# Later loads of router tables and norm rows, and a first weight chunk split in two halves

### What is the reference?

```python
def gated_mixer(x, w_in, rel_bias, ...):
    proj = x @ w_in                       # 1024 x 5376
    q, k, v, u, g = jnp.split(proj, list(SPLIT_POINTS), axis=-1)
    ...  # attention with rel_bias for q, k, v; GLU, convolution of width 31, LayerNorm, swish for u
    merged = gates[:, :, 0] * attn_branch + gates[:, :, 1] * conv_branch
    return merged @ w_o

def reference(...):
    h = gated_mixer(x, ...)
    x = layer_norm(ALPHA * x + h, ln_mix_g, ln_mix_b)
    m = grouped_moe(x, router_w, w_gu, w_dn)   # softmax router, best group, two experts in it
    return layer_norm(ALPHA * x + m, ln_ffn_g, ln_ffn_b)
```

### What was edited?

GpSimd issues the seven loads of the router's tables and norm rows after the loads of the expanded bias tables. Chunk 0 is fetched by two DMAs, each of four k slices (`FRONT = KT // 2`), with a semaphore of its own for the front half. ScalarE and VectorE split the front half behind the fourth k slice of x, and the back half behind the eighth. Step 0 on TensorE begins on the front half and waits for the back half at k = 4.

```diff
             pool.dma_start(relb[0:NBUCKET], rel_bias).then_inc(tab_in, 16)
-            pool.dma_start(upper, c_square[1]).then_inc(small_in, 16)
-            ...   # iota, cst, spair, rw, lnm x2: the same lines as below
             pool.wait_ge(gt_sb, NG)
             ...
                     pool.dma_start(bm12[:, g - 1, a], ...).then_inc(bm_in, 16)
+            pool.dma_start(upper, c_square[1]).then_inc(small_in, 16)
+            pool.dma_start(iota, c_square[2]).then_inc(small_in, 16)
+            pool.dma_start(cst, c_square[3, :, 0:96]).then_inc(small_in, 16)
+            pool.dma_start(spair, c_square[4, 0:2 * HPG, :].rearrange("(h m) c -> h m c", m=2)).then_inc(small_in, 16)
+            pool.dma_start(rw, router_w.rearrange("(k p) e -> p k e", p=P)).then_inc(small_in, 16)
+            for j, v in enumerate((ln_mix_g, ln_mix_b)):
+                pool.dma_start(lnm[:, j], bass.AP(v.tensor, 0, [[0, P], [1, D]])).then_inc(ln_in, 16)

 # SyncE, chunk n
-                sp.dma_start(in_tiles(raw_m[n % RM], n), mixer_source(n)).then_inc(raw_in[n % RM], 16)
+                dst, src = in_tiles(raw_m[n % RM], n), mixer_source(n)
+                if n == 0:
+                    sp.dma_start(dst[:, 0:FRONT], src[:, 0:FRONT]).then_inc(front_in, 16)
+                    dst, src = dst[:, FRONT:], src[:, FRONT:]
+                sp.dma_start(dst, src).then_inc(raw_in[n % RM], 16)

 # TensorE, step s
-                if first:
+                if s == 0:
+                    pe.wait_ge(front_lo, 1)
+                elif first:
                     pe.wait_ge(lo_ready, n + 1)
 ...
                         if s == 0:
+                            if k == FRONT:
+                                pe.wait_ge(lo_ready, 1)
                             pe.wait_ge(xl_ready, k + 1)

 # ScalarE
+            cut_at = FRONT * CC
             for k in range(KT):
                 act.wait_ge(xT_done, k + 1)
                 act.activation(xh[:, k], ps[:, k], ACT.Copy).then_inc(xh_ready, 1)
-                if k == 4:
-                    cut(0)
+                if k == FRONT - 1:
+                    act.wait_ge(front_in, 16)
+                    act.activation(hi_m[0][:, 0:cut_at], raw_m[0][:, 0:cut_at], ACT.Copy).then_inc(front_hi, 1)
+            act.wait_ge(raw_in[0], 16)
+            act.activation(hi_m[0][:, cut_at:], raw_m[0][:, cut_at:], ACT.Copy).then_inc(hi_ready, 1)

 # VectorE
-                if k == 4:
-                    cut(0)
+                if k == FRONT - 1:
+                    dve.wait_ge(front_hi, 1)
+                    dve.tensor_tensor(lo_m[0][:, 0:cut_at], raw_m[0][:, 0:cut_at], hi_m[0][:, 0:cut_at].bitcast(F32),
+                                      ALU.subtract).then_inc(front_lo, 1)
+            dve.wait_ge(hi_ready, 1)
+            dve.tensor_tensor(lo_m[0][:, cut_at:], raw_m[0][:, cut_at:], hi_m[0][:, cut_at:].bitcast(F32),
+                              ALU.subtract).then_inc(lo_ready, 1)
```

More of the change, by code:

```diff
@@ L55 @@
 HALF = P // 2
+FRONT = KT // 2
 LARGE_AT = (0, 1, 3, 4, 6, 7, 9, 10, 11, 12)
@@ L271, in build @@
         raw_in = [sem(f"raw_in{s}") for s in range(RE)]
+        front_in, front_hi, front_lo = sem("front_in"), sem("front_hi"), sem("front_lo")
         hi_ready, lo_ready = sem("hi_ready"), sem("lo_ready")
```

### Where does the old version spend its time?

The page is one execution under the profiler, slowest core; times in us unless marked ns, Lnnn a source line. Parts: engine busy times, 40 slices in busy tenths (PEclk is TensorE's granted clock), DMA queues, the critical chain, the costliest instruction groups (busy, mean ns, idle before and its releaser), DMA issues.

```text
span 1100.5 us, 11943 instructions
## 1 busy us (share of the span) xinstructions
PE 960.0 (87%) x4398; PEld 773.9 (70%) x4398; DVE 833.2 (76%) x752; ACT 625.5 (57%) x548; POOL 160.7 (15%) x95
## 2 busy tenths in 40 slices
PE   3999999999999996569999999998999999988630
PEld 3788797978778785458777877776878886656420
DVE  3289837374773857678989988988899988989848
ACT  3223515153463324146878787878777778988722
POOL 3110000000000012050020211201120001133414
PEclk7999999999999996689999999999999999999865
DMA  8552212122232357259999999999999999999141
GB/s 272 154 174 80 77 39 71 44 72 82 77 115 77 134 230 287 90 198 346 382 383 381 389 404 381 382 389 406 374 381 384 375 380 395 391 390 385 46 160 77
DMA packets 71570, 271.09 MB, mean 246 GB/s; under 512 B 6823, under 2 KB 28331, under 8 KB 53600
## 3 DMA queue, kind: packets, MB, share of 16 engines
q1 hardware_dynamic: 64352, 252.72, 60.8%
q0 software_dynamic: 7168, 17.68, 4.7%
HBM read 265.07 MB, written 13.69 MB: 253 GB/s over the span
## 4 chain that ended last, share of the span: by engine, by line
PE 63%; DVE 21%; ACT 6%; issue 5%; DMA 3%; SPq 0%; DVEq 0%; ACTq 0%; POOLq 0%
PE ps L833 21%; PE ps L866 10%; PE ps L573 9%; PE ps L574 8%; PE ps L575 8%; DVE lo_m L1345 6%; DVE lo_e L1345 4%; ACT hi_m L1043 2%; DMA raw_m<-in_w_in 2%; PE ps L805 1%; ACT hi_e L1043 1%; DVE ot L1315 1%; PE ps L598 1%; DVE he L1549 1%; DVE stats L1327 1%
## 5 line engine op out<-in xcount | busy, mean ns | idle before, releaser
L1345 DVE TENSOR_TENSOR lo_m<-raw_e,hi_m 128x2048 fp32r<-128x2048 f32 x102 | 231.8, 2287 | 40.7 <-ACT hi_m L1043 40.4
L1043 ACT ACTIVATE hi_m<-raw_e 128x2048 fp32r<-128x2048 f32 x102 | 194.5, 1915 | 57.8 <-PE ps L833 40.8
L1345 DVE TENSOR_TENSOR lo_e<-raw_e,hi_e 128x2048 fp32r<-128x2048 f32 x51 | 116.6, 2286 | 13.3 <-ACT hi_e L1043 12.0
L573 PE MATMUL ps<-xh,hi_m 128*128 128x512 f32 x288 | 116.9, 406 | 10.2 <-DVE lo_m L1146 10.2
L1146 DVE TENSOR_TENSOR lo_m<-raw_m,hi_m 128x2048 fp32r<-128x2048 f32 x28 | 64.1, 2291 | 66.9 <-ACT hi_m L908 66.8
L574 PE MATMUL ps<-xl,hi_m 128*128 128x512 f32 x288 | 114.4, 397 | 0.0
L575 PE MATMUL ps<-xh,lo_m 128*128 128x512 f32 x288 | 113.9, 395 | 0.0
L1043 ACT ACTIVATE hi_e<-raw_e 128x2048 fp32r<-128x2048 f32 x51 | 97.7, 1915 | 27.3 <-PE ps L833 15.8
L833 PE MATMUL ps<-hi_m,xeh 128*128 128x512 f32 x344 | 98.3, 408 | 10.2 <-DVE lo_m L1345 5.9
L833 PE MATMUL ps<-lo_m,xeh 128*128 128x512 f32 x344 | 94.0, 396 | 0.0
L833 PEld LDWEIGHTS ps<-hi_m,xeh 128*128 128x128 f32 x344 | 63.4, 192 | 35.1 <-DVE lo_m L1345 20.4
(11 more groups left out here) (290 smaller groups left out, 1779.1 us busy)
## 6 DMA issues: line engine op xcount, KB each, us to landing
raw_e<-in_expert_w_gate_up SPq DMA_DIRECT2D x85, 1024.0 KB, 7.1
raw_e<-in_expert_w_down SPq DMA_DIRECT2D x68, 1024.0 KB, 7.7
raw_m<-in_expert_w_gate_up SPq DMA_DIRECT2D x51, 1024.0 KB, 7.3
raw_m<-in_w_in SPq DMA_DIRECT2D x21, 1024.0 KB, 5.2
raw_m<-in_w_o SPq DMA_DIRECT2D x4, 1024.0 KB, 4.9
yt<-yd SPq DMA_DIRECT2D x4, 1024.0 KB, 8.0
gtab<-grow POOLq DMA_DIRECT2D x3, 768.0 KB, 9.4
xt<-in_x SPq DMA_DIRECT2D x4, 512.0 KB, 6.6
```

The costliest lines, as they stand in the source:

```text
L573: pe.matmul(dst, a, c, start=first, stop=False)
L1043: act.activation(hi_e[q % HE], raw_e[q % RE], ACT.Copy).then_inc(hi_ready, 1)
L1345: dve.tensor_tensor(lo_e[q % HE], raw_e[q % RE], hi_e[q % HE].bitcast(F32), ALU.subtract).then_inc(lo_ready, 1)
```

### What were the times without the change?

| | before |
|---|---|
| median of 3 runs | 1101.06 us |
| span of the profiled execution | 1100.5 us |
| TensorE busy | 960.0 us (87%) |
| VectorE busy | 833.2 us (76%) |
| ScalarE busy | 625.5 us (57%) |
| GpSimd busy | 160.7 us (15%) |
| DMA, moved over the span | 271.09 MB, 246 GB/s |
| chain that ended last, by engine | PE 63%, DVE 21%, ACT 6%, issue 5%, DMA 3% |

### Faster or slower?

Run time went down by 0.66%.

The changed kernel takes 1091.90 us, median of six runs (1091.31 to 1096.54), against 1099.99 us for the kernel before beside it; the ratio is 0.9934, 95% interval 0.9913 to 0.9956. The profiled execution, the slowest of the six, has a span of 1094.6 us; before it was 1100.5. Single executions of the kernel before lie far apart (1095.80 to 1101.31 in this series), so a ratio says more than a difference of two profiles.

The account below looks back on a forecast made before the run. Only the first weight chunk was taken to bound the start; earlier landing and half splits bring the first product from 24.05 to near 17.4 us, 6.6 sooner, of which 6.2 is taken off: 1094.8 us, range 1092.6 to 1097.6.

Parts of the forecast that it names:

- the start bounds the stage: At the kernel's start, only the first weight chunk was said to bound: ScalarE waits 4.0 us for it, until 19.8.
- an earlier start reaches the end: From TensorE's first product on: every microsecond of an earlier start shifts all that follows; nothing later waits for a fixed time.
- 6.2 us were forecast to go: First product near 17.4 instead of 24.05 us, 6.6 us sooner; 6.2 taken off, leaving a little for a later front half.
- The half splits: Splitting the chunk's front half at the start: about 0.95 us for half a high part, 1.15 for half a low part.
- the landing of the first chunk: At the start: 1.3 MB moved away at 358 GB/s saves 3.6 us; chunk lands near 16.1, front half near 14.6.
- The strongest risk: First two steps: back half late, TensorE stalls, 36 more products at 0.43 instead of 0.23 us, 7.2 us, giving 1102 us.
- The clock's rise: TensorE's start: the clock rises as before, some 4.4 us after the first product, with 12 products at 0.43 us each.
- The moved loads cost nothing where they went: Behind the bias tables, the loads meet a DMA share of 0.70 in 37 to 64 us; chunks wanted every 11 to 13.

### Why was the prediction right on the whole, and which step of it failed?

**The main cause of the outcome.** The kernel is faster because TensorE's first product no longer waits for the whole first weight chunk. Two traces of the kernel before start that product at 24.05 and 22.39 us, two of the changed kernel at 16.13 and 16.04: 6.3 to 8.0 us sooner. That is the size of the gain: 1091.67 against 1098.71 us on one chip (ratio 0.9941, interval 0.9924 to 0.9958), 1091.90 against 1099.99 in the first series (0.9934). Halving the chunk does it alone: with the loads left ahead of the bias tables and only the halves made, the kernel took 1091.87 us beside the changed kernel's 1091.67.

**Right: the start bounds the stage, and an earlier start reaches the end.** The prediction held that nothing later waits for a fixed time, so that a microsecond at the first product is one at the end. When TensorE of the changed kernel was made to wait for both halves, its first product moved from 16.1 to 19.60 us and the median rose from 1091.9 to 1096.07 (in another series). From the first product to the end, five traces of four kernels (the changed one, the loads alone, the halves alone twice, the late start) need the same: 1090.0 - 16.04 = 1074.0 us, 1091.5 - 17.49 = 1074.0, 1088.2 - 15.06 = 1073.1, 1090.2 - 16.21 = 1074.0 and 1093.5 - 19.60 = 1073.9. The kernel before is not among them: its two traces took 1076.4 and 1082.6 us from the first product to the end. In them the lead of the changed kernel's second trace is 8.0 and 6.3 us at the first product and still 7.5 and 5.5 at the start of VectorE's last norm steps ahead of its work on the router's products (412.9 us against 420.4 and 418.4); what they lost beyond that, they lost from the router's stage on. Whether the kernel before loses more there as a rule two traces cannot show; the medians differ by 7.0 us, which lies between those two leads.

**Right in size, with some luck.** 6.2 us were forecast to go, from 24.05 to 17.4 at the first product less a little. The ratios make it 6.5 to 7.3 us of 1101, and 0.9934 of the 1101.06 is 1093.8, inside the forecast range of 1092.6 to 1097.6; the measured median of 1091.90 lies a little under the forecast range, beside a kernel before that was itself 1.1 us faster in that series than the 1101.06 the forecast started from. The trace that the terms came from had x late (12.8 us, 10.4 in the second trace). That put both ends of the forecast lead too late: the old start is 22.39 in the second trace, and the new one came at 16.1 and not 17.4, because the high parts of x began at 11.8 us and not at 13.2. The half splits took 1.08 and 1.23 us, near the 0.95 and 1.15 that were estimated.

**Wrong: the landing of the first chunk, and the share of the gain laid to the moved loads.** The prediction let the chunk land near 16.1 us because 1.3 MB less ran ahead of it, and its front half near 14.6, just before ScalarE had four high parts of x at 15.2. With the loads left in place the same terms put the front half near 18.2 us and the first product near 20.3 (18.2 and two half splits of 0.95 and 1.15), so some 3 of the forecast 6.6 us hung on the loads (an estimate from the prediction's own terms). Measured beside the halves, moving the loads was worth 0.2 us (1091.67 against 1091.87), which is nothing within the spread.

Two things failed. First, the size: with the loads moved and no halves the chunk landed at 12.8 us (one trace), against 18.1 and 19.8 with the loads ahead, 5.3 to 7.0 us sooner and not 3.6. Nor did the loads run ahead of it: they are issued at 5.1 to 8.7 us, the chunk at 2.6.

Second, and this matters more, the two parts of the change take away the same wait, so their gains do not add. In the kernel before ScalarE waits 4.0 to 4.8 us for the chunk after five high parts of x. Moving the loads alone ends that wait (first product at 17.49 us, 1093.98 us, ratio 0.9955). Halving alone ends it too, since the front half landed at 12.0 and 12.3 us with the loads still ahead (12.4 and 12.7 with them moved), before ScalarE wanted it; and it also spares one high part of x and half of each split on the way to the first product: 0.5 us, 1.91 to 1.08 on ScalarE and 2.29 to 1.23 on VectorE, 2.4 us together, which is the distance from 17.49 to the 15.06 us of the halves alone in a trace where x came at the same time. Once the halves are there, what sets the start is x, and not the chunk: the landing of x, its transposes, four high parts, then one half split.

**The strongest risk did not come.** It was a stall of TensorE between the halves that would hold the clock at its lower level. The back half's low part ended at 19.60 us, with TensorE still in the front half's twelve products (0.43 us each from 16.13, to about 21.3), and there was no gap. The clock's rise came later after the start than forecast: the granted clock is 0.50 in 16 to 20 us and 0.71 in 20 to 24, and the products become short (0.23 us apart instead of 0.43) 6.4 us after the first one, where it was 4.7 in the first trace before. Four more products at 0.2 us each are 0.8 us; the lead on the kernel before shrinks by 0.7 us there, from 7.9 to 7.2.

**The profiled pair differ less than the start.** 7.9 us at the start, and 7.2 when the clock had risen, became 5.9 in the spans, since the changed kernel's profiled execution ran the router's stage at 0.50 of the clock (47 matmuls in 10.03 us against 7.35). Another execution of it had 7.41 us there at 0.64, and its span was 1090.0.

**The moved loads cost nothing where they went.** They landed between 57 and 64 us, the DMA share of 37 to 64 us rose from 0.70 to 0.92, and TensorE was busy for 27.00 of the 27.00 us, as forecast.

The Trainium skill's page "DMA: Bandwidth & Descriptors", section "Issuing engines are not separate DMA queues", says that transfers issued by different engines run on the same 16 DMA engines and interleave. The traces agree: chunk 0, issued at 2.6 us by SyncE, before all the seven loads, landed 5.3 us or more sooner as one DMA once GpSimd's later loads were gone.

### What carries over to other kernels?

When two edits are aimed at one wait, price each alone: the second may find nothing left, as the moved loads did here (1091.67 us with them, 1091.87 without). Where the first product waits for a whole tile at the start, as here, split the first load and its preparation, and let the consumer begin on the first part; then look at what has become the limit, here the arrival and the splitting of x. Before building a sum on landing times at the start of a kernel, see whether a second trace has the same ones.

### What was not expected of the hardware?

- With the same loads ahead of and beside it, chunk 0 landed at 18.1 and 19.8 us as one DMA of 1 MB, and its second half at 15.2 and 15.8 as two DMAs of 512 KB (the first half at 12.0 and 12.3). Why two smaller ones did so stays open. It held only beside those loads: with them moved, the one DMA landed at 12.8 us in its one trace and the second half at 12.6 to 14.3 in three, so there the halves brought the whole no sooner. The same page of the Trainium skill, under "Rules for kernel authors", wants 1 MiB or more per DMA for the highest bandwidth; for this start the smaller ones were the better, since the first product needs only the first half (ratio 0.9942 with the halves alone).
- Loads of 1.3 MB, issued later by another engine, held a chunk that had been issued before them up by 5.3 to 7.0 us, more than the 3.6 us that they take at the 358 GB/s moved in 16 to 20 us. A front half of 512 KB in its place they did not hold up (12.0 and 12.3 us with them, 11.1 to 12.7 without). Neither was explained.
- x landed at 12.8 us in one trace of the kernel before and at 10.4 in another, with nothing changed.
- The time from the first product to the end was 1073.1 to 1074.0 us in five traces and 1076.4, 1078.5 and 1082.6 in the other three. The 1073.1 is that of the halves alone in the trace where only 9 products at the start ran 0.43 us apart; in the other four it was 13 or 14. In the changed kernel's pair of traces the 4.5 us of difference (1078.5 against 1074.0) comes with a granted clock that stays at 0.50 in the router's stage in one and not in the other.
